# Six value tiles of the second attention computed as block-product pairs with the gates, and the causal mask subtracted by GpSimd

**Profile.** The page is one execution under the profiler, slowest core; times in us unless marked ns, Lnnn a source line. Parts: engine busy times, 40 slices in busy tenths (PEclk is TensorE's granted clock), DMA queues, the critical chain, the costliest instruction groups (busy, mean ns, idle before and its releaser), DMA issues.

```text
span 2586.5 us, 32804 instructions
## 1 busy us (share of the span) xinstructions
PE 2510.2 (97%) x12818; PEld 2103.8 (81%) x12818; DVE 1618.7 (63%) x2541; ACT 1217.1 (47%) x1856; POOL 1135.5 (44%) x759
## 2 busy tenths in 40 slices
PE   5999999999999999999999999999999999999998
PEld 3788898877888888878788888888888888888886
DVE  7564998487555656675833366666776777754343
ACT  4343888344444443332533345544666666642132
POOL 0322544428787773444487334224332223325233
PEclk9999999999999999999999999999999999999999
DMA  6134001322221226553333322212111111157442
GB/s 274 66 108 145 1 1 66 114 79 93 90 82 74 90 102 238 185 175 106 109 109 119 122 74 80 92 66 98 58 50 63 61 58 50 58 208 272 150 183 98
DMA packets 84458, 275.81 MB, mean 107 GB/s; under 512 B 9392, under 2 KB 9520, under 8 KB 84304
## 3 DMA queue, kind: packets, MB, share of 16 engines
q1 hardware_dynamic: 84304, 273.71, 29.9%
HBM read 219.54 MB, written 54.13 MB: 106 GB/s over the span
## 4 chain that ended last, share of the span: by engine, by line
PE 77%; DVE 11%; ACT 5%; DMA 2%; issue 2%; POOL 1%; SPq 1%; DVEq 0%; ACTq 0%; POOLq 0%
PE ps L614 11%; PE ps L616 11%; PE ps L615 11%; PE ps L985 7%; PE ps L987 7%; PE ps L986 7%; PE ps L848 5%; PE ps L825 4%; PE ps L1042 2%; PE ps L806 2%; PE ps L807 2%; DVE wf L3055 2%; PE ps L1044 2%; PE ps L1043 2%; DVE wr L2397 1%
## 5 line engine op out<-in xcount | busy, mean ns | idle before, releaser
L3386 POOL TENSOR_TENSOR hl<-raw,hl 128x1024 fp32r<-128x1024 f32 x161 | 405.4, 2520 | 919.9 <-ACT hl L1401 919.7
L614 PE MATMUL ps<-ht,hl 128*128 128x512 f32 x1552 | 627.7, 404 | 16.6 <-DVE ht L2446 9.5
L616 PE MATMUL ps<-ht,hl 128*128 128x512 f32 x1552 | 608.3, 392 | 0.0
L615 PE MATMUL ps<-ht,hl 128*128 128x512 f32 x1552 | 607.4, 391 | 0.0
L614 PEld LDWEIGHTS ps<-ht,hl 128*128 128x128 f32 x1552 | 293.2, 189 | 78.1 <-DVE ht L2446 9.6
L616 PEld LDWEIGHTS ps<-ht,hl 128*128 128x128 f32 x1552 | 292.6, 189 | 63.8
L615 PEld LDWEIGHTS ps<-ht,hl 128*128 128x128 f32 x1552 | 293.3, 189 | 55.9 <-issue 1.4
L3462 POOL TENSOR_SCALAR wf<-wf,st 128x1024 f32<-128x1024 f32 (+1 forms) x192 | 168.9, 879 | 315.7 <-DVE st L2586 315.6
L1401 ACT ACTIVATE hl<-raw 128x1024 fp32r<-128x1024 f32 x163 | 171.5, 1054 | 176.1 <-PE ps L1044 67.0
L2386 DVE TENSOR_TENSOR ps<-ps,wf 128x512 f32<-128x512 f32 x116 | 80.8, 697 | 152.1 <-PE ps L987 151.9
L2600 DVE TENSOR_TENSOR wr<-ps,wr 128x512 fp32r<-128x512 f32 x192 | 101.0, 554 | 89.8 <-ACT wr L1657 87.3
(11 more groups left out here) (286 smaller groups left out, 5313.0 us busy)
## 6 DMA issues: line engine op xcount, KB each, us to landing
raw<-in_wst SPq DMA_DIRECT2D x243, 512.0 KB, 3.5
wf<-scratch_rows SPq DMA_DIRECT2D x32, 512.0 KB, 5.4
scratch_g<-wf SPq DMA_DIRECT2D x22, 512.0 KB, 2.6
wf<-scratch_g SPq DMA_DIRECT2D x44, 256.0 KB, 4.3
wf<-in_xT SPq DMA_DIRECT2D x16, 512.0 KB, 7.6
htf<-in_wst SPq DMA_DIRECT2D x16, 512.0 KB, 15.4
scratch_ys<-wr SPq DMA_DIRECT2D x16, 512.0 KB, 4.6
ht<-scratch_ys SPq DMA_DIRECT2D x32, 256.0 KB, 5.8
```

The costliest lines, as they stand in the source:

```text
L614: self.op.matmul(out, wh, xh[:, c], start=(j == 0), stop=False)
L615: self.op.matmul(out, wh, xl[:, c], start=False, stop=False)
L616: t = self.op.matmul(out, wl, xh[:, c], start=False, stop=(j == kt - 1))
L3386: self.op.tensor_tensor(K.hl[:, u * 2048 + 1024:u * 2048 + 2048], K.raw[:, i % 3 * 1024:(i % 3 + 1) * 1024], hi.bitcast(F32), ALU.subtract ...
```

**Starting point.**

- time, median of 3 (lowest to highest): 2590.92 us (2589.76 to 2591.01)
- profiled execution: span: 2586.5 us
- TensorE matmul busy: 2510.2 us (97%)
- VectorE busy: 1618.7 us (63%)
- ScalarE busy: 1217.1 us (47%)
- GpSimd busy: 1135.5 us (44%)
- window 1262 to 1466 us (nearly all of the stage of gates): TensorE 202.68 of 204 us, GpSimd 146.13
- window 2013 to 2074 us (one period of the second attention): TensorE 60.79 of 61 us, VectorE 44.85, ScalarE 38.46, GpSimd 19.14
- TensorE's granted clock in both windows: 1.00 of full speed

**Task.**

```python
def _forgetting_attention(q, k, v, log_f):
    seqlen = q.shape[2]
    scale = ATT_HEAD_DIM ** -0.5
    fcum = jnp.cumsum(log_f, axis=-1)
    outs = []
    for blk in range(seqlen // ATT_BLOCK):
        q0, q1 = blk * ATT_BLOCK, (blk + 1) * ATT_BLOCK
        s = jnp.einsum('bhqd,bhkd->bhqk', q[:, :, q0:q1], k[:, :, :q1]).astype(jnp.float32) * scale
        s = s + fcum[:, :, q0:q1, None] - fcum[:, :, None, :q1]
        qpos = q0 + jnp.arange(ATT_BLOCK)
        kpos = jnp.arange(q1)
        s = jnp.where(kpos[None, :] <= qpos[:, None], s, -jnp.inf)
        prob = jax.nn.softmax(s, axis=-1)
        outs.append(jnp.einsum('bhqk,bhkd->bhqd', prob.astype(v.dtype), v[:, :, :q1]))
    return jnp.concatenate(outs, axis=2)

def _hybrid_layer(x, pre_g, w_in, ...):
    h = _rmsnorm(x, pre_g)
    proj = jnp.einsum('bld,de->ble', h, w_in)
    z_ssm, xbc, dt_raw, q, k, v, f_raw, z_att, g_ssm, g_att = jnp.split(proj, _offsets(IN_SPLITS), axis=-1)
    ...
    y = _ssd_chunked(...)
    y_ssm = ...
    o = _forgetting_attention(heads(q), heads(k), heads(v), log_f)
    y_att = (o.astype(f32) * jax.nn.silu(z_att.astype(f32))).astype(x.dtype)
    p_ssm = jnp.einsum('ble,ed->bld', y_ssm, w_branch_ssm)
    p_att = jnp.einsum('ble,ed->bld', y_att, w_branch_att)
    merged = jax.nn.sigmoid(g_ssm) * p_ssm + jax.nn.sigmoid(g_att) * p_att
    out = jnp.einsum('bld,de->ble', merged, w_out)
    return x + _rmsnorm(out, post_g)
```

**Modification.** The value tiles 1 to 6 leave the order of plain weight tiles. They are put ahead of the pairs of the stage of gates as three more pairs (9 become 12); ScalarE copies each product out of PSUM, SyncE stores it to a scratch tensor, and in the attention loads tile p + 1 back in period p. The fillers of the periods 0 to 5 have the queries alone, in other numbers by step. `mask` moves from VectorE to GpSimd, for all periods: it waits for the `top` of the block before it, and stands in GpSimd's queue ahead of `weigh` of the block before its own. Three hunks that repeat the same condition on other engines are left out.

```diff
--- before.py
+++ after.py
@@ -70,7 +70,9 @@
         s += [("w", "z", 2 * g), ("w", "z", 2 * g + 1)]
     s += [("w", "k", 0), ("w", "v", 0), ("w", "q", 0)]
     for p in range(1, 8):
-        s += [("w", "v", p), ("w", "q", p), ("w", "k", p)]
+        if p not in EARLY_V:
+            s.append(("w", "v", p))
+        s += [("w", "q", p), ("w", "k", p)]
     s += [("w", "ga", 7), ("w", "za", 7)]
     for name in ("bs", "ba", "out2_0", "out2_1"):
         s += [("w", name, n) for n in range(8)]
@@ -81,7 +83,9 @@
 
 
 UP_PAIRS = [(("up", NFF + f), ("up", f)) for f in range(PLAIN, NFF)]
-GATE_PAIRS = [(("gs", 4), ("gs", 5)), (("gs", 6), ("gs", 7)), (("za", 0), ("za", 1)),
+EARLY_V = range(1, 7)
+GATE_PAIRS = [(("v", 1), ("v", 2)), (("v", 3), ("v", 4)), (("v", 5), ("v", 6)),
+              (("gs", 4), ("gs", 5)), (("gs", 6), ("gs", 7)), (("za", 0), ("za", 1)),
               (("za", 2), ("za", 3)), (("za", 4), ("za", 5)), (("ga", 0), ("ga", 1)),
               (("ga", 2), ("ga", 3)), (("ga", 4), ("ga", 5)), (("za", 6), ("ga", 6))]
 
@@ -534,6 +538,8 @@
         return {13: 1, 14: 4, 16: 3}.get(s, 0) if own else 0
     if p == 7:
         return (0, 3, 4, 1, 3, 1, 3, 1, 2, 1, 3, 1, 2, 1, 1)[s + 2]
+    if p + 1 in EARLY_V:
+        return (0, 1, 1, 0, 1, 0, 1, 0, 1, 0, 1, 0, 1, 0, 1, 0)[s + 2] if s < 14 else 0
     return (0, 3, 4, 1, 3, 1, 2, 0, 2, 0, 3, 1, 2, 0, 2, 0)[s + 2] if s < 14 else 0
 
 
@@ -1265,10 +1271,13 @@
         self.empties(1, ("qraw", 0, 0), ("qraw", 0, 1))
         for p in range(8):
             self.run(late)
-            self.to_tokens(8, [("vraw", p, 0), ("vraw", p, 1)], 2, ("v2", p))
+            self.to_tokens(8, [("v_in", p)] if p in EARLY_V else [("vraw", p, 0), ("vraw", p, 1)], 2,
+                           ("v2", p))
             self.empties(2, ("vstack2", p))
             if p < 7:
-                self.fillers = [raw_rows("v", p + 1, "vraw"), raw_rows("q", p + 1, "qraw")]
+                self.fillers = [raw_rows("q", p + 1, "qraw")]
+                if p + 1 not in EARLY_V:
+                    self.fillers.insert(0, raw_rows("v", p + 1, "vraw"))
                 late = after_fillers(self, self.keys(p + 1))
             else:
                 self.fillers = [gate(p), silu_z(p)]
@@ -1957,6 +1966,10 @@
                 self.wait_ge(*K.at("stored_gated", i - 1, t))
             else:
                 self.wait_ge(*K.at("stored_gs", 2 if t else 3))
+            if st.pairs[i][t][0] == "v":
+                self.op.activation(w(21 if t else 22), K.ps[0 if t else 1][:, :],
+                                   ACT.Copy).then_inc(*self.done("gated_by", i, t))
+                return
             self.op.activation(w(21 if t else 22), K.ps[0 if t else 1][:, :], ACT.Tanh,
                                scale=0.5).then_inc(*self.done("gated", i, t))
 
...
@@ -2570,15 +2585,6 @@
         else:
             self.op.tensor_reduce(m, ps, AX, ALU.max, negate=True).then_inc(*self.done("top", A, g))
 
-    def mask(self, h, qt):
-
-        K = self.K
-        c = K.w(20 + h % 2)[:, qt * 128:qt * 128 + 128]
-        self.wait_ge(*K.at("fcum", h))
-        self.wait_ge(*K.at("maskr"))
-        self.op.tensor_tensor(c, c, K.maskr[:, :].bitcast(F32),
-                              ALU.subtract).then_inc(*self.done("masked", h, qt))
-
     def soft(self, A, g):
         K = self.K
         den, rd = (K.st[:, 4 * (g % 16) + j:4 * (g % 16) + j + 1] for j in (1, 2))
@@ -3258,11 +3268,7 @@
                 g = 16 * p + s
                 self.fill(fills(p, s))
                 if s + 2 < 16:
-                    if s == -2:
-                        self.mask(2 * p, 7)
                     self.top(2, g + 2, 2 * p + (s + 2) // 8, 7 - (s + 2) % 8, 9 + (g + 2) % 3, True)
-                    if s + 3 < 16:
-                        self.mask(2 * p + (s + 3) // 8, 7 - (s + 3) % 8)
                 if 0 <= s + 1 < 16:
                     self.soft(2, g + 1)
                 if s >= 3 and s % 2 == 1:
@@ -3452,6 +3458,17 @@
                 self.tail(qk_tail(p, n), *tail_steps(p))
         self.last_tails()
 
+    def mask(self, h, qt):
+
+        K = self.K
+        if qt < 7:
+            self.wait_ge(*K.at("top", 2, 8 * h + 6 - qt))
+        c = K.w(20 + h % 2)[:, qt * 128:qt * 128 + 128]
+        self.wait_ge(*K.at("fcum", h))
+        self.wait_ge(*K.at("maskr"))
+        self.op.tensor_tensor(c, c, K.maskr[:, :].bitcast(F32),
+                              ALU.subtract).then_inc(*self.done("masked", h, qt))
+
     def weigh(self, A, g, qt, p, causal):
 
         K = self.K
...
@@ -3674,6 +3693,10 @@
                 if late is not None and s + 2 >= 16:
                     for _ in range(5):
                         next(late, None)
+                if s == -2:
+                    self.mask(2 * p, 7)
+                if s + 3 < 16:
+                    self.mask(2 * p + (s + 3) // 8, 7 - (s + 3) % 8)
                 if s + 2 < 16:
                     self.weigh(2, g + 2, 7 - (s + 2) % 8, 9 + (g + 2) % 3, True)
                 if p == 7 and s == LAST_FILL:
@@ -4087,8 +4110,15 @@
         late = steps(0)
         for p in range(8):
             self.run(late)
+            if p + 1 in EARLY_V:
+                self.wait_ge(*K.at("turned", ("v2", p), 1))
+                self.wait_ge(*K.at("stored_gated", p // 2, p % 2))
+                self.op.dma_start(w(8), d["v"][p + 1]
+                                  ).then_inc(*self.lands("v_in", "v_in", p + 1))
             if p < 7:
-                self.fillers = [raw_rows("v", p + 1), raw_rows("q", p + 1)]
+                self.fillers = [raw_rows("q", p + 1)]
+                if p + 1 not in EARLY_V:
+                    self.fillers.insert(0, raw_rows("v", p + 1))
                 late = after_fillers(self, keys(p + 1))
             else:
                 self.fillers = [gate(p), silu_z(p)]
@@ -4238,7 +4268,7 @@
 
 
 SCRATCH = {"r1": [128, 1024], "x1": [8, 128, 1024], "g": [NFF, 128, 1024], "xres": [8, 128, 1024], "rows": [32, 1024],
-           "gs": [8, 128, 1024], "ga": [8, 128, 1024], "ys": [2, 8, 128, 1024], "za": [8, 128, 1024], "ya": [8, 128, 1024], "m1": [8, 128, 1024]}
+           "v": [8, 128, 1024], "gs": [8, 128, 1024], "ga": [8, 128, 1024], "ys": [2, 8, 128, 1024], "za": [8, 128, 1024], "ya": [8, 128, 1024], "m1": [8, 128, 1024]}
 
 
 def layout(x, c, w_ada, b_ada, g_norm1, w_in, g_q, g_k, g_tok_v, w_s, b_s, g_attn_out, g_tok_out,
```

More of the change, by code:

```diff
@@ L2188, in attend2 @@
             if p < 7:
-                self.fillers = [values(p + 1), queries(p + 1)]
+                self.fillers = [queries(p + 1)]
+                if p + 1 not in EARLY_V:
+                    self.fillers.insert(0, values(p + 1))
                 late = after_fillers(self, keys(p + 1))
```

**After the run.** The kernel now needs 2.1% more time.

The kernel became slower: 2645.65 us, median of 4 runs (2642.99 to 2647.01), against 2590.34 us (4 runs, 2586.5 to 2591.01). The ratio is 1.0214, with a 95% interval of 1.0202 to 1.0226, or about 55 us. The prediction was 2636 us, with a range of 2602 to 2654.

A forecast was written before the change was run, and what follows sets the result against it. The prediction took TensorE to bound both stages touched, with a ring limiting attention steps once fillers leave. Terms +56.8 - 10 + 2 gave about +48 us, shaded to 2636 us, range 2602 to 2654 us in 8 cases of 10.

The forecast's parts named there:

- The three pairs: Stage of gates: 252 more matmuls at 0.225 us each, all on the path, +56.8 us.
- The ring: Attention steps: GpSimd's mask closes a loop with VectorE's maximum, one step at a time; 2.47 us each, 34.6 for 14.
- The six periods: Attention periods losing value fillers: each of some 60.6 us shortens only about 1.7 us, in all -10 us.
- The last two periods: Attention periods 6 and 7, fillers kept: each may gain a microsecond or so in length, +2 us together.
- The sum of +48 us: Whole kernel: +56.8 - 10 + 2, shaded a little to 2636 us because large and small blocks can overlap better.
- The other side: Attention: ring has slack, TensorE stays full, all 65 us return against 56.8; about 2583 us; chance of faster 0.1.

**Why the prediction was right.**

The main cause of the measured outcome: the value tiles had been fillers, work that TensorE did while the softmax of the attention was under way. Put into the stage of gates, where TensorE had hardly any idle time, they cost their full length; taken out of the attention, they left gaps and hardly shortened it. Three more pairs made the stage of gates 57.1 us longer (182.2 to 239.4). The six periods of the attention (a period is two heads in 16 steps) that lost their value fillers gave back only 5.7 us of the 57 that TensorE's fall in busy time (60.4 to 50.9 us each) would have allowed, since the steps of the softmax have a length of their own. Even with no mask at all, six periods gave back 6 us each, 36 us, and the kernel took 2611.7 us. The rest of the +58.6 us of the profiled span is in the two last periods and what follows (+4.8), and 2.45 us that are there before the stage of gates starts, where the change does nothing; in the first 60 us the granted clock of that execution was 0.86, against 0.91 before.

Point by point, by the terms of the forecast:

- **The three pairs, forecast +56.8 us from the mean distance of the matmuls.** Measured +57.1 us, with TensorE 99.6% full (238.30 of 239.36). Right.
- **The ring (maximum on VectorE, reciprocal, scaling on GpSimd, the mask behind it in GpSimd's queue, next maximum), forecast from mean durations as 2.47 us a step, 34.6 us for 14 steps.** Measured 34.93 us in the period shown; the parts too came out as forecast: mean maximum 0.76 us, mean scaling 0.75 us, mask 0.46 us where 0.5 was estimated. That the ring and not another thing is meant by these numbers was shown by a run that only exchanged mask and scaling in GpSimd's queue: 12 us faster (2633.6), a period of 57.7 for 59.8 us. That the sum came so near is in part luck: the forecast let the ring bind all 14 steps, while the maximum waited last for the mask in only 7 of them, and with the ring opened in this way the 14 steps still took 32.8 us.
- **The six periods, forecast -10 us (1.7 each).** Measured -5.7 us, 0.95 each. This term was mis-sized. The 14 steps gave 1.3 us of a period (36.25 to 34.93), and the forecast put the start of a period at no change, where 0.4 were lost again. The first mask is now GpSimd's and stands in its queue behind the split of a weight tile (2.4 us), so the first maximum starts 3.31 us after the split of the values and not 3.05, and the second waits 0.49 us for its mask. That first maximum is what TensorE's scores wait for, 1.9 of its 8.9 idle us a period.
- **The last two periods, forecast +2 us.** Measured +1.7 us in the first of them and 3.1 us from there to the end. The size was too small: moving the mask alone, with every filler in place, cost 13 us over eight periods, 1.65 each. This and the term before it are the two that were mis-sized, by 4.3 and 2.8 us.
- **The sum of +48 us, shaded to +45 because large and small blocks can overlap.** +55 was measured. The shading had no number behind it and went the wrong way.
- **The other side, all of the 65 us given back and the kernel at 2583 us.** It did not happen. With the mask back on VectorE and the tiles early the kernel took 2630.2 us, and with no mask anywhere 2611.7 us. TensorE's busy time in the six periods fell by 57 us and not by the 65 that were counted for the matmuls taken out. Gaps may explain it: a matmul ahead of a gap counts with its whole length, some 0.39 us for 512 columns, instead of 0.225. TensorE's waits in the periods 1 to 5 are 41, some 8 a period, so this is at most 8 us in six periods, by an estimate from these numbers.

One thing the forecast had too simple: it let the ring alone stand for the attention's loss. The ring was what bound the changed kernel, but a second limit lay just 2 us behind it. With the ring opened in either of two ways (the mask ahead of the scaling in GpSimd's queue, or back on VectorE) a period stops at 57.7 or 57.6 us, and without any mask at 54.6, while TensorE's work fills 50.9. Of these last 7 us, 1.6 (1.9 with the mask on GpSimd) are a wait of TensorE's scores for the first maximum, which comes late because the first mask meets GpSimd's split of a weight tile; the wait is gone in the run without a mask. In that run TensorE still waited 2.3 us a period for VectorE's half of the split of the transposed blocks and 1.5 for GpSimd's scaling, and what holds those is not settled. The one attempt on them, the reciprocal put ahead of the maximum, made it worse (2639.0 against 2630.2 us), because VectorE then waited for the exponential. A first mask made ahead of GpSimd's split was not tried; by the run without a mask it is worth at most 1.8 us a period.

**What to carry to other kernels.**

Count what a filler is worth where it is taken out, not only how long it runs: put the steps' own length without it (here at least 54.6 us) beside the period, and at most the difference to the old period (60.6) comes back. When a small operation moves to another engine, write down what stands ahead of it in that engine's queue and what that waits for; 0.46 us of mask behind 0.75 us of scaling closed a ring, and the move cost 1.7 to 2.2 us a period, although it took over 4 us from the engine that it left. If it must move, its place in the queue decides: against the place on VectorE (2630.2 us) it cost 3.4 us ahead of the scaling (2633.6), hardly more than single runs scatter, and 15.5 behind it (2645.7).

**What the runs showed of the hardware.**

The same mask of 128 columns takes GpSimd 0.46 us. VectorE takes 0.28 us for 112 of the 128 masks of the kernel before, but 1.70 us for the first mask of a period, made while GpSimd splits a weight tile. In the kernel before, VectorE first, then GpSimd:

```profile
1955.42 1.70 DVE L2579 TENSOR_TENSOR wf<-wf,maskr 128x128 f32<-128x128 f32 x1
...
1958.60 0.28 DVE L2579 TENSOR_TENSOR wf<-wf,maskr 128x128 f32<-128x128 f32 x1
```

```profile
1954.56 2.41 POOL L3386 TENSOR_TENSOR hl<-raw,hl 128x1024 fp32r<-128x1024 f32 x1 [14.94 <-ACT hl L1401]
```

The slow one ends at 1957.12, just after GpSimd's at 1956.97. Once more in most periods a mask runs into such a split and takes 0.82 to 0.89 us; the one that starts at 1909.88 ends at 1910.74, and GpSimd's split at 1910.60. The Trainium skill, "GPSIMD Engine Reference", section "Specifications", says that GpSimd shares its SBUF interfaces with VectorE, with contention for VectorE instructions that have two SBUF inputs; the mask is one of these, and this trace agrees. The scores' maximum, which reads PSUM and SBUF, was not stretched: in the run without a mask the one that starts at 2000.68 lay wholly within GpSimd's split (1999.76 to 2002.17) and took its usual 1.23 us.
